# Second feed-forward layer of a decoder step: each product as three rounded matmul passes of 138 columns, weights and operands split on the chip

## The chip, the cores and the metric

The program runs on the 8 NeuronCores of one Trainium2 chip. Every core runs the same instructions on its own data, and no core waits for another. The metric is the device time of the slowest core in microseconds. The kernel before took 1051.22 us, the median of 3 runs (1050.37 to 1052.03).

## The reference

One decoder layer for a prompt of 1024 tokens and 8 samples of 8 tokens, D_MODEL = 1024, D_FF = 2816, all float32:

```python
def swiglu(x, wi, wo):
    g, u = jnp.split(x @ wi, 2, axis=-1)
    return (jax.nn.silu(g) * u) @ wo

x = layer_norm(DEEPNORM_ALPHA * x + 0.5 * swiglu(x, ffn_wi[0], ffn_wo[0]), ln_g[0], ln_b[0])
# one projection of x; sliding-window attention, retention, gates
x = layer_norm(DEEPNORM_ALPHA * x + merged @ w_o, ln_g[1], ln_b[1])
x = layer_norm(DEEPNORM_ALPHA * x + 0.5 * swiglu(x, ffn_wi[1], ffn_wo[1]), ln_g[2], ln_b[2])
```

The change concerns the last of these lines, the second feed-forward layer.

## The kernel before, in words

Each core takes one 128-token tile of the prompt as its own rows and 10 sample rows. The first feed-forward layer and the keys of the retention are computed for all tiles that precede the own one, up to about 740 us of the profiled execution. There the operands stand as rounded float32 pairs: a high half that ScalarE writes by a copy into the rounded type, and a low half that VectorE makes by subtracting it. One product is then three matmul passes of 512 columns (`three`, lines 1515 to 1520), each one instruction.

From about 742 us on the core works on its own 138 columns (128 own rows and 10 sample rows, `W2`). This part is a list of blocks, `BLOCKS`: for each block of 128 output columns, `gemm(n)` (line 1699) multiplies 8 weight tiles of 128x128 (22 in the down blocks) by the transposed activations and sums them in one of three PSUM banks, `bank(n % 3)`. The weights come in units of 8 tiles (512 KB) through nine slots, `w_slot`; SP issues the load of unit u when the block that last used unit u - 9 has ended (`load_unit`). A product here is a single plain float32 matmul at line 1726:

```python
ins = mm(bank(n % 3, n=width), w_slot[u % SLOTS][:, place * P:(place + 1) * P],
         rhs[:, k * pitch + col:k * pitch + col + width], start=k == 0, stop=k == depth - 1)
```

The order is written out by hand in `own_rows_order()` (lines 115 to 137), and every engine walks the same list `ORDER`. Around the change it is: eight output-projection blocks `o`, each followed by a transpose of the last result and its residual on VectorE (`OT`); the last own state and the sample state (`SO`); the second layer norm (`LN`, 0), in which VectorE normalizes y, TensorE transposes it, and ScalarE and VectorE write the normalized and scaled rows to `x2T`; the state update `SU`, 1 on VectorE; then 22 pairs of a gate block `g` (ScalarE applies silu into `sg`) and an up block `u` (VectorE multiplies into `hT`), and 8 down blocks `d`, each with `OT`. `AFF` after the third up block applies the layer norm's scale and shift to the rows y on VectorE; the residuals of the down blocks need them. The last layer norm and the stores end the program.

A wait names a semaphore and a count; an engine works its instructions in order, so what stands behind a waiting instruction waits too.

Of the kernel before, what the change touches and what calls it, by code (L numbers as in the profile page):

```python
# [96 lines left out]
NUNITS = TILE0[-1] // UNIT  # L97
SLOTS = 9
# [15 lines left out]

def own_rows_order():
# [10 lines left out]
    for n, (kind, i) in enumerate(BLOCKS):  # L126
        if kind == "g" and i == 0:
            out += [("OT", KT - 1), ("SO", 0), ("LN", 0), ("SU", 1)]
# [6 lines left out]
        if (kind, i) == ("u", 2):  # L135
            out.append(("AFF", 0))
# [27 lines left out]
def hybrid_layer(nc, w, c, o):  # L164

    with ExitStack() as ctx:
# [28 lines left out]
        def fr(ap):  # L195
# [94 lines left out]
        x2T = at("x2T", 34 * K, KT * W2)  # L290
        hT = at("hT", 66 * K, NJ * W2)
# [4 lines left out]
        x_loaded = [sem(f"x_loaded{t}") for t in range(NT)]  # L296
# [40 lines left out]
            sem(n) for n in ("x2t_done", "x2_act", "x2_dve", "x2_rows", "y_ready")]  # L337
        out_stored, y_stored = sem("out_stored"), sem("y_stored")
# [80 lines left out]

        def wait_read(eng, n):  # L420

            mine, count = read_count(n)
            eng.wait_ge(dve_read if mine else act_read, count)
# [19 lines left out]
        def _(sp):  # L443
            def load_x(t):
                sp.dma_start(y_tile(t), w["x_rows"][t * P:(t + 1) * P, :]).then_inc(x_loaded[t], 16)
# [57 lines left out]
            def load_unit(u):  # L503
# [46 lines left out]
        def _(pool):  # L550
# [68 lines left out]
            for kind, i in ORDER:  # L619
# [20 lines left out]
                elif kind == "LN":  # L640
# [3 lines left out]
                    if i == 0:  # L644
                        pool.wait_ge(m_ready, KT)
                        rows_to_all(2, ln_g3, ln_b3, ln3_rows)

        @block.scalar
        def _(act):
# [8 lines left out]
            def copy(dst, src, sem_=None):  # L658
# [3 lines left out]
                return ins  # L662

# [152 lines left out]
            for kind, i in ORDER:  # L816
                if kind == "B":
                    what, j = BLOCKS[i]
                    width, _ = block_rows(i)
                    src = bank(i % 3, n=width)  # L820
                    if what in ON_DVE:
# [23 lines left out]
                    elif what == "g":  # L845
                        if j >= 2:
                            wait_read(act, NUMBER["u", j - 2])
                        nc.scalar.activation(sg[j % 2][:], src, ACT.Silu).then_inc(act_read, 1)
                elif kind == "VT":
# [69 lines left out]
                elif kind == "LN":  # L919
                    if i == 0:  # L920
                        act.wait_ge(x2t_done, 1)
                        for k in range(KT // 2):
                            nc.scalar.activation(x2T[:, k * W2:k * W2 + P], ps[:, 3 * BANK + k * P:3 * BANK + (k + 1) * P], ACT.Identity,  # L923
                                                 bias=ln_cols[:, KT + k:KT + k + 1], scale=ln_cols[:, k:k + 1]).then_inc(x2_act, 1)

        @block.vector
        def _(dve):
# [184 lines left out]
            def c11_to_y(i):  # L1112
                dve.wait_ge(x_loaded[i], 16)
# [7 lines left out]
            def u_to_c21(i):  # L1121
                dve.wait_ge(x_loaded[i + 4], 16)
                y_add(i + 4, 0, ALPHA, part(u_sum, i))

            def p3_to_c22(i):
                dve.wait_ge(x_loaded[i + 4], 16)
# [237 lines left out]
            for kind, i in ORDER:  # L1364
                if kind == "B":
# [701 lines left out]
```

## Time and profile before

| | |
|---|---|
| median of the timed runs | 1051.22 us |
| profiled execution, its own time | 1049.02 us |
| span of its slowest core (4) | 1047.4 us |
| spans of the 8 cores | 1040.8 to 1047.4 us |
| TensorE busy | 1017.3 us (97%) |
| VectorE, ScalarE, GpSimd busy | 615.4, 306.1, 50.8 us |
| second feed-forward layer on TensorE | from 908.8 to 1036.5 us |
| mean granted TensorE clock | 0.991 to 0.997 on the 8 cores |

The profiled execution lies 2.2 us below the median. PE is TensorE's matmul stream and PEld its stream of weight loads, which overlap. Busy time of a group is the sum of its records where records of other groups stand between them; records of matmuls are longer than the distance from one to the next, since they are pipelined. So the cost of a pass is read from how many start in a stretch, not from its mean length.

### The profile page before, as it was taken

To read this page: it belongs to the slowest core of one execution; us is meant where nothing else is said; L and a number is where in the kernel's file an instruction comes from. 1 tells how busy PE (TensorE), PEld (TensorE's weight loads), DVE (VectorE), ACT (ScalarE), POOL (GpSimd) and SP (SyncE) were. 2 spreads that over 40 slices of the span, in tenths; PEclk is the share of its full clock that TensorE was granted. 3 is DMA by queue.
4 is the path that set the end of the run, shared out by engine and by line. 5 is a ranking of instruction groups with operands and counts; after the bars stand their busy time and mean duration, and the time that the engine had idled before them with its cause. 6 is when DMAs were issued, how large, how long until landed. Compare 5 with 4: busy or idle time off the path is not lost.

```text
span 1047.4 us, 15768 instructions; the slowest of 8 cores (1040.8 to 1047.4 us)
## 1 busy us (share of the span) xinstructions
PE 1017.3 (97%) x5637; PEld 881.5 (84%) x5637; DVE 615.4 (59%) x871; ACT 306.1 (29%) x491; POOL 50.8 (5%) x96
## 2 busy tenths in 40 slices
PE   5899999999999999999999999999999999999996
PEld 4688888888888888878888788878999899899995
DVE  3998666766757757657897798883016403520013
ACT  4532222232232222344444444241322610200000
POOL 0020000000000000000000010000201000100000
PEclk9999999999999999999999999999999999999998
DMA  7234332342242330599958443410447568698862
GB/s 233 91 101 142 110 112 90 101 130 92 83 149 70 112 120 31 173 273 279 290 148 226 133 138 98 161 41 1 149 144 242 173 225 281 222 306 280 281 235 74
DMA packets 73456, 165.99 MB, mean 158 GB/s; under 512 B 6616, under 2 KB 30390, under 8 KB 71968
## 3 DMA queue, kind: packets, MB, share of 16 engines
q1 hardware_dynamic: 66516, 136.90, 42.3%
q0 software_dynamic: 6720, 28.02, 7.8%
q8 instruction: 47, 0.77, 0.3%
q14 instruction: 29, 0.24, 0.1%
q10 hardware_dynamic: 144, 0.07, 0.0%
HBM read 142.49 MB, written 22.72 MB: 158 GB/s over the span
## 4 chain that ended last, share of the span: by engine, by line
PE 92%; DVE 3%; DMA 2%; issue 2%; ACT 1%; DVEq 0%; SPq 0%; POOL 0%; ACTq 0%; POOLq 0%
PE ps L1726 24%; PE ps L1518 21%; PE ps L1520 21%; PE ps L1519 21%; PE ps L1523 2%; PE ps L1724 1%; DMA b_raw<-in_ffn_wo 1%; DMA b<-in_x_cols 1%; DVE xc_lo L964 1%; DVE x_s L974 0%; DVE u_lo L979 0%; ACT xc_hi L659 0%; DVE y L942 0%; PE ps L1796 0%; ACT u_hi L659 0%
## 5 line engine op out<-in xcount | busy, mean ns | idle before, releaser
L1518 PE MATMUL ps<-xc_hi,u_hi 128*128 128x512 f32 x616 | 241.9, 393 | 16.2 <-DVE xc_lo L964 12.7
L1519 PE MATMUL ps<-xc_lo,u_hi 128*128 128x512 f32 x616 | 241.2, 392 | 0.0
L1520 PE MATMUL ps<-xc_hi,u_lo 128*128 128x512 f32 x616 | 241.1, 391 | 0.0
L1518 PEld LDWEIGHTS ps<-xc_hi,u_hi 128*128 128x128 f32 x616 | 116.7, 189 | 41.4 <-issue 17.0
L1520 PEld LDWEIGHTS ps<-xc_hi,u_lo 128*128 128x128 f32 x616 | 116.6, 189 | 24.5
L1519 PEld LDWEIGHTS ps<-xc_lo,u_hi 128*128 128x128 f32 x616 | 116.8, 190 | 24.1
L1518 PE MATMUL ps<-b_hi,h_hi 128*128 128x512 f32 x308 | 120.5, 391 | 1.5 <-ACT u_sum L659 0.7
L1520 PE MATMUL ps<-b_hi,h_lo 128*128 128x512 f32 x308 | 119.9, 389 | 0.0
L1519 PE MATMUL ps<-b_lo,h_hi 128*128 128x512 f32 x308 | 119.8, 389 | 0.0
L1726 PE MATMUL ps<-x,w_slot 128*128 128x138 f32 (+2 forms) x672 | 97.9, 289 | 0.0
L1726 PEld LDWEIGHTS ps<-x,w_slot 128*128 128x128 f32 x672 | 86.8, 190 | 3.0 <-issue 1.6
L1726 PE MATMUL ps<-x2T,w_slot 128*128 128x138 f32 x704 | 84.8, 283 | 0.5 <-ACT x2T L923 0.5
L1726 PEld LDWEIGHTS ps<-x2T,w_slot 128*128 128x128 f32 x704 | 84.6, 192 | 0.7 <-issue 0.7
L659 ACT ACTIVATE h_hi<-h_raw 128x512 fp32r<-128x512 f32 x77 | 48.7, 633 | 120.2 <-PE ps L1520 74.2
L659 ACT ACTIVATE u_hi<-wa 128x1024 fp32r<-128x1024 f32 x43 | 45.5, 1058 | 130.5 <-PE ps L1520 117.0
L979 DVE TENSOR_TENSOR u_lo<-wa,u_hi 128x1024 fp32r<-128x1024 f32 x43 | 52.5, 1220 | 45.0 <-ACT u_hi L659 44.9
L1518 PEld LDWEIGHTS ps<-b_hi,h_hi 128*128 128x128 f32 x308 | 57.8, 188 | 14.7 <-issue 3.0
L1012 DVE TENSOR_TENSOR h_lo<-h_raw,h_hi 128x512 fp32r<-128x512 f32 x77 | 52.8, 686 | 26.3 <-ACT b_hi L659 26.3
L1520 PEld LDWEIGHTS ps<-b_hi,h_lo 128*128 128x128 f32 x308 | 57.8, 188 | 12.2
L1519 PEld LDWEIGHTS ps<-b_lo,h_hi 128*128 128x128 f32 x308 | 57.8, 188 | 11.9
L659 ACT ACTIVATE u_hi<-ws 128x1024 fp32r<-128x1024 f32 x32 | 33.9, 1060 | 113.2 <-PE ps L1520 100.7
L942 DVE SCALAR_TENSOR_TENSOR hT<-sg,ps 128x138 f32<-128x138 f32 x22 | 6.6, 298 | 70.2 <-PE ps L1726 70.2
(289 smaller groups left out, 1281.1 us busy)
## 6 DMA issues: line engine op xcount, KB each, us to landing
w_slot<-in_w_own SPq DMA_DIRECT2D x128, 512.0 KB, 5.0
wa<-in_ffn_wi SPq DMA_DIRECT2D x44, 512.0 KB, 5.1
h_raw<-h_spill SPq DMA_DIRECT2D x77, 256.0 KB, 4.2
h_spill<-tm POOLq DMA_DIRECT2D x11, 1024.0 KB, 5.6
b_raw<-in_ffn_wo SPq DMA_DIRECT2D x33, 256.0 KB, 5.7
h_spill<-u_h POOLq DMA_DIRECT2D x11, 512.0 KB, 4.1
b_t<-in_ffn_wo SPq DMA_DIRECT2D x22, 256.0 KB, 6.2
b<-in_x_cols SPq DMA_DIRECT2D x8, 512.0 KB, 11.7
```

What stands on the lines that cost most here:

```text
L659: ins = nc.scalar.activation(dst, src, ACT.Copy)
L942: return nc.vector.scalar_tensor_tensor(out=out, in0=in0, scalar=scalar, in1=in1, op0=op0, op1=op1)
L964: tt(piece(xc_lo[i], p), piece(x_block[i], p), fr(piece(xc_hi[i], p)), ALU.subtract).then_inc(xb_lo, 1)
L979: tt(u_lo[s][:], w_src(g, i)[:], fr(u_hi[s][:]), ALU.subtract).then_inc(u_dve, 1)
L1012: tt(h_lo[s][:], h_raw[raw][:], fr(h_hi[s][:]), ALU.subtract)
L1518: mm(out, a_hi, b_hi, start=first, stop=False, skip_group_check=onto)
L1519: mm(out, a_hi, b_lo, start=False, stop=False, skip_group_check=onto)
L1520: return mm(out, a_lo, b_hi, start=False, stop=last, skip_group_check=onto)
L1523: return nc.tensor.transpose(out, src, ident[0:rows, 0:rows])
L1724: mm(bank(rot_bank(j), n=P), kxT[k][:, h * DK:(h + 1) * DK], w_slot[u % SLOTS][:, place * P:(place + 1) * P], start=k == 0, stop=k == dept ...
L1726: ins = mm(bank(n % 3, n=width), w_slot[u % SLOTS][:, place * P:(place + 1) * P], rhs[:, k * pitch + col:k * pitch + col + width], start=k ...
```

## The change

The blocks g, u and d (`ROUNDED`) no longer use the plain matmul. For each weight tile k of a block TensorE issues three matmuls on rounded operands: low weight half by high operand half (`low_weight`), then high weight half by high and by low operand half (`high_weight`). For this

- every weight unit of the layer is split when it is six units ahead of its use (`SPLIT` in the order): ScalarE copies the raw 128x1024 slot to `w2_hi`, VectorE subtracts to `w2_lo`; there are six pairs of them. The first four splits stand in the output-projection blocks 3 to 6, the next two between the layer norm and the sample state's update;
- `x2T` is also written as high and low halves, `x2T_both`, and `hT` gives way to `hT_both`, written by way of two small buffers `h_new`;
- the first gate and up blocks are issued together: all their low-weight matmuls, then all high-weight ones (`rounded`);
- a slot is reloaded when its low half is made (`w2_lo_ready`), no longer when its block has ended;
- the scale and shift of y (`AFF`) move from VectorE to GpSimd, behind the layer norm's row loads;
- the loads of x_rows count on the semaphores of x_cols.

```diff
+ROUNDED = ("g", "u", "d")
+UNITS0 = TILE0[NUMBER["g", 0]] // UNIT
+SPLITS = 6
+EARLY_SPLITS = 4
...
+def splits_after(n):
+
+    return [v for v in range(SPLITS, NUNITS - UNITS0) if unit_user(UNITS0 + v - SPLITS) == n]
...
-            out += [("OT", KT - 1), ("SO", 0), ("LN", 0), ("SU", 1)]
+            out += [("OT", KT - 1), ("SO", 0), ("LN", 0)] + [("SPLIT", v) for v in range(EARLY_SPLITS, SPLITS)] + [("SU", 1)]
...
-        if (kind, i) == ("u", 2):
-            out.append(("AFF", 0))
+        if kind == "o" and 3 <= i < 3 + EARLY_SPLITS:
+            out.append(("SPLIT", i - 3))
+        out += [("SPLIT", v) for v in splits_after(n)]
...
+                elif u >= SLOTS + UNITS0:
+                    sp.wait_ge(w2_lo_ready, u - SLOTS - UNITS0 + 1)
...
+                        pool.wait_ge(ln2_rows, 32)
+                        pool.wait_ge(x2t_done, 3)
+                        for rows, yt in ((P, y_tile(OWN)), (SQ, y[0:SQ, 0:D])):
+                            link(nc.gpsimd.tensor_tensor(yt, yt, ln_g[0:rows, :], ALU.mult))
+                            nc.gpsimd.tensor_tensor(yt, yt, ln_b[0:rows, :], ALU.add).then_inc(x2_rows, 1)
...
+                    if what == "u":
+                        wait_read(act, i)
+                        copy(hT_both[:, 2 * j * W2:(2 * j + 1) * W2], h_new[j % 2][:], hT_act)
+                        continue
...
+                elif kind == "SPLIT":
+                    act.wait_ge(w_loaded[(UNITS0 + i) % SLOTS], 16 * ((UNITS0 + i) // SLOTS + 1))
+                    if i >= SPLITS:
+                        act.wait_ge(blk_done, unit_user(UNITS0 + i - SPLITS) + 1)
+                    elif i == 0:
+                        act.wait_ge(out_stored, 16 * (2 + 2 + 2 * SB + 1))
+                    copy(w2_hi[i % SPLITS][:], split_raw(i)[:], w2_hi_ready)
...
+                            x2_hi(k)
+                        act.wait_ge(x2_dve, 1)
+                        copy(hi_of(x2T_both, KT, P, W2), cut(x2T, KT, P, W2), x2_act)
+                        act.wait_ge(x2_dve, 2)
+                        for k in range(KT // 2, KT):
+                            x2_hi(k)
...
-                        stt(hT[:, cols], sg[j % 2][:], 0.5, src, ALU.mult, ALU.mult).then_inc(dve_read, 1)
+                        if j >= 2:
+                            dve.wait_ge(hT_act, j - 1)
+                            dve.wait_ge(hT_dve, j - 1)
+                        stt(h_new[j % 2][:], sg[j % 2][:], 0.5, src, ALU.mult, ALU.mult).then_inc(dve_read, 1)
+                        dve.wait_ge(hT_act, j + 1)
+                        wait_read(dve, i)
+                        h0 = 2 * j * W2
+                        tt(hT_both[:, h0 + W2:h0 + 2 * W2], h_new[j % 2][:], fr(hT_both[:, h0:h0 + W2]), ALU.subtract).then_inc(hT_dve, 1)
+                elif kind == "SPLIT":
+                    dve.wait_ge(w2_hi_ready, i + 1)
+                    tt(w2_lo[i % SPLITS][:], split_raw(i)[:], fr(w2_hi[i % SPLITS][:]), ALU.subtract).then_inc(w2_lo_ready, 1)
...
+                    dve.wait_ge(x2_act, KT // 2)
+                    for k in range(KT // 2):
+                        ins = x2_plain(k)
+                    link(ins)
+                    dve.wait_ge(x2_act, KT // 2 + 1)
+                    x2_low(0)
+                    dve.wait_ge(x2_act, KT + 1)
+                    dve.wait_ge(x2_dve, 2)
+                    x2_low(KT // 2)
...
+            def low_weight(n, k, first):
+
+                v, ws = w2_tile(n, k)
+                both = x2T_both if BLOCKS[n][0] != "d" else hT_both
+                pe.wait_ge(w2_lo_ready, v + 1)
+                mm(bank(n % 3, n=W2), w2_lo[v % SPLITS][:, ws], both[:, 2 * k * W2:(2 * k + 1) * W2], start=first, stop=False)
+
+            def high_weight(n, k, last):
+
+                v, ws = w2_tile(n, k)
+                both = x2T_both if BLOCKS[n][0] != "d" else hT_both
+                w = w2_hi[v % SPLITS][:, ws]
+                mm(bank(n % 3, n=W2), w, both[:, 2 * k * W2:(2 * k + 1) * W2], start=False, stop=False)
+                ins = mm(bank(n % 3, n=W2), w, both[:, (2 * k + 1) * W2:2 * (k + 1) * W2], start=False, stop=last)
+                if last:
+                    ins.then_inc(blk_done, 1)
...
+                if kind == "g" and j == 0:
+                    pe.wait_ge(state_out, 2)
+                    wait_read(pe, n - 2)
+                    half = KT // 2
+                    for k0 in (0, half):
+                        pe.wait_ge(x2_act, half + 1 if k0 == 0 else KT + 1)
+                        for b in (n, n + 1):
+                            for k in range(k0, k0 + half):
+                                low_weight(b, k, k == 0)
...
+                for k in range(depth):
+                    if kind == "d" and j and k == depth // 2:
+                        rows_out(j - 1 + KT)
+                    if kind == "d" and j == 0:
+                        pe.wait_ge(hT_act, k + 1)
+                        pe.wait_ge(hT_dve, k + 1)
+                    low_weight(n, k, k == 0)
+                    high_weight(n, k, k == depth - 1)
```

TensorE at the layer's entrance, from the last state products on (k_own, k_m), through the transposes of y, to the first products of the gate block. Before:

```order
L1760 MATMUL ps<-v_own,k_own 128x256 x4
L1732 MATMUL ps<-v_smp,k_m 128x256 x4
L1523 MATMUL ps<-ident,y 128x128 [waits hat_own]
L1523 MATMUL ps<-ident,y 128x128 x3
L1523 MATMUL ps<-ident,y 128x10 [waits hat_smp]
L1523 MATMUL ps<-ident,y 128x10 x7
L1523 MATMUL ps<-ident,y 128x128 [waits hat_own]
L1523 MATMUL ps<-ident,y 128x128 x3
L1726 MATMUL ps<-x2T,w_slot 128x138 [waits act_read,state_out,x2_dve,x2_act,w_loaded8]
L1726 MATMUL ps<-x2T,w_slot 128x138 [waits x2_act] x3
L1726 MATMUL ps<-x2T,w_slot 128x138 [waits x2_dve] x4
L1726 MATMUL ps<-x2T,w_slot 128x138 [waits act_read,w_loaded0]
```

The same place now, from the last four transposes on:

```order
L1596 MATMUL ps<-ident,y 128x128 x3
L1765 MATMUL ps<-x2T_both,w_lo 128x138 [waits act_read,state_out,x2_act,w2_lo_ready]
L1765 MATMUL ps<-x2T_both,w_lo 128x138 [waits w2_lo_ready] x7
L1765 MATMUL ps<-x2T_both,w_lo 128x138 [waits x2_act,w2_lo_ready]
L1765 MATMUL ps<-x2T_both,w_lo 128x138 [waits w2_lo_ready] x7
L1772 MATMUL ps<-x2T_both,w_hi 128x138 [waits x2_dve]
L1773 MATMUL ps<-x2T_both,w_hi 128x138
```

Two blocks of eight plain matmuls have become 16 low-weight matmuls and then 32 high-weight ones; further on each tile is three matmuls in a row (lines 1765, 1772, 1773).

VectorE at the same place, from the writing of x2T to the states. Before:

```order
L1485 TENSOR_TENSOR x2T<-ps,ln_cols 128x8x10 [waits x2t_done]
L1486 TENSOR_TENSOR x2T<-x2T,ln_cols 128x8x10 [waits dve_step]
L1489 TENSOR_SCALAR x2T<-ps,ln_cols 128x128 [waits x2t_done]
L1489 TENSOR_SCALAR x2T<-ps,ln_cols 128x128 x3
L942 SCALAR_TENSOR_TENSOR st<-st,ps 128x256 [waits su_done]
L942 SCALAR_TENSOR_TENSOR st<-st,ps 128x256 x3
```

Now:

```order
L1549 TENSOR_SCALAR x2T<-ps,ln_cols 128x128 [waits x2t_done]
L1549 TENSOR_SCALAR x2T<-ps,ln_cols 128x128 x3
L1549 TENSOR_SCALAR x2T<-ps,ln_cols 128x128 [waits x2_act]
L1549 TENSOR_SCALAR x2T<-ps,ln_cols 128x128 x3
L1554 TENSOR_TENSOR x2T_both<-x2T,x2T_both 128x4x138 [waits dve_step,x2_act]
L1554 TENSOR_TENSOR x2T_both<-x2T,x2T_both 128x4x138 [waits x2_act,x2_dve]
L1442 TENSOR_TENSOR w_lo<-w_slot,w_hi 128x1024 [waits w2_hi_ready] x2
L992 SCALAR_TENSOR_TENSOR st<-st,ps 128x256 [waits su_done]
L992 SCALAR_TENSOR_TENSOR st<-st,ps 128x256 x3
```

Four more writes of x2T, two subtractions and two weight splits stand ahead of the sample state `st`, for which the second gate block waits.

## Rows read from the trace of the kernel before

**Rows 1.** The page: busy time of engines, granted clock in 40 slices

```profile
PE 1017.3 (97%) x5637; PEld 881.5 (84%) x5637; DVE 615.4 (59%) x871; ACT 306.1 (29%) x491; POOL 50.8 (5%) x96
...
PEclk9999999999999999999999999999999999999998
```

**Rows 2.** Stretches: length, busy (x count) of PE, PEld, DVE, ACT, POOL, PEclk, DMA

```profile
909.00:993.00 84.00, 84.00 (x701) 84.00 (x702) 14.38 (x36) 7.60 (x23) 1.55 (x2) 0.98 0.87 280
...
993.00:1036.50 43.50, 43.50 (x372) 43.33 (x370) 6.94 (x29) 2.01 (x7) 0.00 (x0) 1.00 0.53 187
...
1036.50:1047.00 10.50, 0.60 (x4) 0.15 (x2) 6.85 (x13) 0.29 (x1) 0.72 (x1) 0.75 0.16 54
```

**Rows 3.** Chain of waits: start us, length us, engine and line, x records

```profile
907.17 1.52 ACT x2T L923 x4
...
908.84 92.58 PE ps L1726 x770
...
1001.63 5.19 PE ps L1726 x44
```

**Rows 4.** Groups by shape, this layer: busy us, mean ns, idle before

```profile
L1726 PE MATMUL ps<-x2T,w_slot 128*128 128x138 f32 x704 | 84.8, 283 | 0.5 <-ACT x2T L923 0.5
...
L1726 PEld LDWEIGHTS ps<-x2T,w_slot 128*128 128x128 f32 x704 | 84.6, 192 | 0.7 <-issue 0.7
...
L1726 PE MATMUL ps<-hT,w_slot 128*128 128x138 f32 x352 | 42.8, 280 | 0.0
```

**Rows 5.** Rounded passes of the first layer: groups of weight loads, a stretch

```profile
L1518 PEld LDWEIGHTS ps<-xc_hi,u_hi 128*128 128x128 f32 x616 | 116.7, 189 | 41.4 <-issue 17.0
...
L1519 PEld LDWEIGHTS ps<-xc_lo,u_hi 128*128 128x128 f32 x616 | 116.8, 190 | 24.1
...
500.00:540.00 40.00, 39.98 (x177) 32.81 (x176) 36.52 (x60) 19.33 (x35) 0.00 (x0) 1.00 0.78 243
```

**Rows 6.** Weight loads of other widths by group, four in time order

```profile
L1523 PEld LDWEIGHTS ps<-ident,y 128*128 128x128 f32 x72 | 8.1, 140 | 2.6 <-issue 2.0
...
L1896 PEld LDWEIGHTS ps<-probT_s,vc 128*64 128x64 f32 x8 | 0.6, 136 | 0.1
...
L1818 PEld LDWEIGHTS ps<-qrT,kT 128*16 128x16 f32 x8 | 0.3, 93 | 0.0
...
844.17 0.31 PEld L1896 LDWEIGHTS ps<-probT_s,vc 128*64 128x64 f32 x4
```

**Rows 7.** Stretch of plain narrow passes of 128 and 144 columns

```profile
745.00:772.00 27.00, 27.00 (x234) 26.89 (x233) 0.00 (x0) 6.09 (x26) 3.41 (x6) 1.00 0.64 199
```

**Rows 8.** Stretches at the layer's entrance and behind it

```profile
908.80:912.00 3.20, 3.16 (x14) 3.19 (x15) 3.20 (x11) 0.00 (x0) 0.24 (x1) 0.50 0.49 191
...
915.00:993.00 78.00, 78.00 (x664) 78.00 (x664) 10.58 (x24) 6.03 (x21) 0.00 (x0) 1.00 0.89 288
```

**Rows 9.** Groups: rounding copy, subtraction, the steps that make h

```profile
L659 ACT ACTIVATE u_hi<-ws 128x1024 fp32r<-128x1024 f32 x32 | 33.9, 1060 | 113.2 <-PE ps L1520 100.7
...
L979 DVE TENSOR_TENSOR u_lo<-wa,u_hi 128x1024 fp32r<-128x1024 f32 x43 | 52.5, 1220 | 45.0 <-ACT u_hi L659 44.9
...
L942 DVE SCALAR_TENSOR_TENSOR hT<-sg,ps 128x138 f32<-128x138 f32 x22 | 6.6, 298 | 70.2 <-PE ps L1726 70.2
...
L848 ACT ACTIVATE sg<-ps 128x138 f32<-128x138 f32 x22 | 6.3, 287 | 72.3 <-PE ps L1726 72.3
```

**Rows 10.** VectorE in time order: start us, length us, what, idle before it

```profile
898.59 0.47 DVE L942 SCALAR_TENSOR_TENSOR y<-y,ps 10x128 f32<-10x128 f32 x2 [1.06 <-PE ps L1523]
...
907.89 0.24 DVE L1485 TENSOR_TENSOR x2T<-ps,ln_cols 128x80 f32<-128x80 f32 x1 [0.43 <-PE ps L1523]
...
908.48 1.36 DVE L1489 TENSOR_SCALAR x2T<-ps,ln_cols 128x128 f32<-128x128 f32 x4
...
909.76 1.40 DVE L942 SCALAR_TENSOR_TENSOR st<-st,ps 128x256 f32<-128x256 f32 x4
```

**Rows 11.** DMA issues from 909 to 993 us: KB each, median us to landing

```profile
w_slot<-in_w_own SPq DMA_DIRECT2D x43, 512.0 KB, 5.5
```

More of the change, by code:

```diff
@@ L337, in hybrid_layer @@
             sem(n) for n in ("x2t_done", "x2_act", "x2_dve", "x2_rows", "y_ready")]
+        w2_hi_ready, w2_lo_ready, hT_act, hT_dve = [sem(n) for n in ("w2_hi_ready", "w2_lo_ready", "hT_act", "hT_dve")]
         out_stored, y_stored = sem("out_stored"), sem("y_stored")
@@ L418, in softmax_of, with hi_of, lo_of, split_raw @@
             return GQ * SQ, HKV, P + SR, prob_s[0:GQ * SQ, :]
+        def hi_of(t, n, w0, w1):
+            return t[:].rearrange("p (k a c) -> p k a c", k=n, a=2)[:, :, 0, w0:w1]
+        def lo_of(t, n, w0, w1):
+            return t[:].rearrange("p (k a c) -> p k a c", k=n, a=2)[:, :, 1, w0:w1]
+        def split_raw(v):
+            return w_slot[(UNITS0 + v) % SLOTS]
         def wait_read(eng, n):
@@ L444, in load_x @@
             def load_x(t):
-                sp.dma_start(y_tile(t), w["x_rows"][t * P:(t + 1) * P, :]).then_inc(x_loaded[t], 16)
+                sp.dma_start(y_tile(t), w["x_rows"][t * P:(t + 1) * P, :]).then_inc(x_in[t // PIECES][t % PIECES], 16)
             def load_block(b, dst):
@@ L662, in copy, with x2_hi @@
                 return ins
+            def x2_hi(k):
+                nc.scalar.activation(x2T_both[:, 2 * k * W2:2 * k * W2 + P], ps[:, 3 * BANK + k * P:3 * BANK + (k + 1) * P], ACT.Identity,
+                                     bias=ln_cols[:, KT + k:KT + k + 1], scale=ln_cols[:, k:k + 1]).then_inc(x2_act, 1)
             def xT_evac(t):
@@ new lines, in high_weight, with rounded @@
+            def high_weight(n, k, last):
[6 more added lines that the diff above has]
+                    ins.then_inc(blk_done, 1)
+            def rounded(n):
+                kind, j = BLOCKS[n]
+                if kind == "u" and j == 0:
+                    return
+                if kind == "g" and j == 0:
[7 more added lines that the diff above has]
+                                low_weight(b, k, k == 0)
+                    for k0 in (0, half):
+                        pe.wait_ge(x2_dve, 3 if k0 == 0 else 4)
+                        for b in (n, n + 1):
+                            for k in range(k0, k0 + half):
+                                high_weight(b, k, k == KT - 1)
+                    return
+                depth = DEPTH.get(kind, KT)
+                for k in range(depth):
[6 more added lines that the diff above has]
+                    high_weight(n, k, k == depth - 1)
@@ L1697, in gemm @@
                     pe.wait_ge(oa_ready, 2)
-                elif (kind, j) == ("g", 0):
-                    pe.wait_ge(state_out, 2)
-                    pe.wait_ge(x2_dve, 1)
                 elif (kind, j) == ("g", 1):
                     pe.wait_ge(st_ready, 2)
+                if kind in ROUNDED:
+                    rounded(n)
+                    return
                 depth = DEPTH.get(kind, KT)
                 for k in range(depth):
-                    if kind in ("o", "d") and j and k == depth // 2:
-                        rows_out(j - 1 + (KT if kind == "d" else 0))
-                    if (kind, j) == ("g", 0):
-                        if k < KT // 2:
-                            pe.wait_ge(x2_act, k + 1)
-                        else:
-                            pe.wait_ge(x2_dve, k - KT // 2 + 2)
-                    elif (kind, j) == ("vr", 0):
+                    if kind == "o" and j and k == depth // 2:
+                        rows_out(j - 1)
+                    if (kind, j) == ("vr", 0):
                         pe.wait_ge(kx_ready, max(k + 1, 4))
@@ L1716, in gemm @@
                         pe.wait_ge(m_ready, k + 1)
-                    elif (kind, j) == ("d", 0):
-                        wait_read(pe, NUMBER["u", k])
                     u, place = divmod(TILE0[n] + k, UNIT)
```

39 lines of the change are left out of this document (23 added, 16 removed).

## The prediction

> **What bounds the kernel now.** I read the page first: TensorE is busy for 1017.3 of the 1047.4 us span [rows 1]. Then the stretches of the second feed-forward layer: from 909 to 993 us (gate and up blocks) and from 993 to 1036.5 us (down blocks) the matmuls fill the stretch to the last hundredth, VectorE works 14.38 and 6.94 us of them, ScalarE 7.60 and 2.01 us [rows 2]. Then the chain of waits: 92.58 us of it from 908.84 us on are this layer's matmuls in one piece, and each down block follows as 44 passes in 5.19 us [rows 3]. So the layer is bound by TensorE alone, and whatever a product costs there is paid 528 times (22 gate and 22 up blocks of 8 products, 8 down blocks of 22).
>
> What is a product now? One plain float32 matmul runs as two passes: 352 products of gate and up are 704 records, each with a weight load of its own [rows 4]. A pass costs 5.19 us / 44 = 118 ns [rows 3], a product 236 ns. 138 columns in 115 ns would be two cycles of 2.4 GHz for each column; the granted clock is 1.00 there [rows 8].
>
> **The products themselves, the large term.** The change replaces two plain passes by three rounded ones (low weight by high operand, high weight by high operand, high weight by low operand). 528 x 3 = 1584 passes stand where 1056 stood. The trace has no rounded pass of 138 columns, so its price is bounded by what it has.
>
> Streaming: the first layer's rounded passes of 512 columns follow each other at 40 us / 177 = 226 ns [rows 5]. That is one cycle a column (213 ns) and 13 ns. For 138 columns the same gives 57.5 + 13 = 71 ns.
>
> Weight load: each rounded pass has its own, even where two passes in a row use the same weights (lines 1518 and 1519 both take u_hi, 616 loads each) [rows 5]. At 512 columns the load lies under the streaming and costs nothing. At 71 ns it can no longer hide if it is longer. How long does it occupy the engine? The records of a load last 93, 136 and 189 ns at 16, 64 and 128 columns of plain operands [rows 4, 6]: about 0.83 ns for each column between the last two, two cycles, on top of a fixed latency that overlaps with the next. Where the matmul behind it is short, that slope can be seen as a real period: four loads of 64 columns, with 8 to 32 columns streamed, take 0.31 us, so (310 - 136) / 3 = 58 ns each, 53 for 64 columns at two cycles and 5 more [rows 6]. For 128 columns I get 107 + 5 = 112 ns. The transposes load 128 columns in records of 140 ns only [rows 6], so a load at one cycle a column exists, but not for ordinary products. And the rounded loads? 189 and 190 ns with 512 columns streamed [rows 5], the same as the plain ones: they are not the cheap kind. From above: narrow plain passes of 128 and 144 columns run at 27.0 us / 234 = 115 ns on the mean, with one load each [rows 7], so a load occupies no more than that.
>
> The pass is the longer of streaming (71) and load (112): I take 112 ns. A product is then 336 ns instead of 236, and 528 x 100 ns = 52.8 us more. Bounds of the load-bound pass: 107 ns (no overhead at all) gives 321 and +44.9 us; 122 ns (the load and the 13 ns that rounded passes show above their columns) gives 366 and +68.6 us. Beyond the mechanism: 71 ns if loads hide after all (213 a product, -12.1 us), and far above if narrow rounded passes stream slowly (below).
>
> A rule of the Trainium skill stands against this reading. Its page "TensorE: Matmul & The Clock Gate", section on weight-path modes, says that a fast weight load is on for 128 weights whenever the input type is not FP32, and a rounded operand might count as such; the load would then be hidden and the sum would go by 71 ns. The trace speaks against it, with 189 ns for the rounded load beside 192 for the plain one [rows 4, 5].
>
> **What the splitting engines must supply.** Each 512 KB unit of weights (8 products) now needs a rounding copy on ScalarE and a subtraction on VectorE. The first layer does both on 128x1024: 1060 and 1220 ns [rows 9]. For two blocks (gate and up) VectorE has 2 x 1.22 + 0.30 for h and about 0.30 for its low half = 3.04 us; ScalarE 2 x 1.06 + 0.29 + 0.29 = 2.70 us. TensorE needs 16 x 336 ns = 5.4 us for the same two blocks. Both are hidden with room. If the pass were 71 ns, TensorE would need 3.4 us and VectorE, with some waits between its steps, would just about keep up. In the output projection four splits come early: VectorE idles 1.06 us in each block [rows 10] and gets 1.22 more. It falls some 0.2 us behind four times, but TensorE only needs the residual of two blocks earlier, and the last block has no split. I count nothing. Should this cover go, it costs under 1 us.
>
> **DMA.** A slot is now reloaded as soon as its low half has been taken, six units ahead of use, instead of when the block has ended; the 43 loads in this stretch landed in 5.5 us [rows 11]. Demand falls from one unit in 1.9 us to one in 2.7 us. Nothing is lost. SP's later stores are queued behind the same loads as before.
>
> **The entrance to the layer.** Before, TensorE began at 908.84 us, after ScalarE's four copies (907.17 and 1.52 us) [rows 3, 10], and ran 14 passes at a granted clock of 0.50 until 912 us [rows 8]. 18 passes were left of the first two blocks, 2.1 us, so they ended at 914.1 us. Now ScalarE does four high halves (to 908.7), the sample columns (to 909.1), and waits for VectorE's plain columns 4 to 7 (to 909.8 as before) before it does the other four (to 911.4). VectorE adds four plain columns (four in 1.36 us, to 911.2) and two subtractions of 552 elements, near 0.7 us each, to 912.7. TensorE: 8 low-weight passes from 909.1 at half clock (1.8 us), a wait, 8 more from 911.4 to about 912.6, then 32 at 112 ns to 916.2. Behind the subtractions VectorE has splits 4 and 5 (2.4 us, to 915.1) and only then the sample state (1.40 us [rows 10]), for which the second gate block waits: 916.5 us. That is 2.4 us later than before, of which 16 x 100 ns = 1.6 us is already in the large term. I add 1 us; 0 if the engines are prompter, 4 if the sparser start leaves the clock at 0.50 for longer.
>
> **At nothing.** The four affine operations on y leave VectorE (1.2 us each, hidden) for GpSimd, whose next user is the residual of the first down block, some 100 us later; its two state stores wait behind them, and nobody waits for those until the end. The semaphore of x_rows is renamed. The low halves of h for the first down block are 0.9 us of work behind the last up block, and their product is the 22nd of that block, 7 us in. The tail after the last matmul (10.5 us [rows 2]) is unchanged.
>
> **Sum.** 52.8 + 1.0 = 53.8 us. The profiled execution took 1049.0 us (1047.4 span and 1.6 around it), so it would come to 1102.8. It lies 2.2 us under the median of the timed runs, 1051.2; from that, 1105.0 us, or 5% more.
>
> **Rivals.**
> 1. The load hides, faster. If a rounded load of 128 columns occupies one cycle a column, as the transposes' do, a pass is 71 ns and the layer shrinks by 12.1 us, with the entrance -11.1: 1040 us. For it: a cheap load exists. Against: the 189 ns of the rounded loads [rows 5]. It decides from a load under 79 ns on, where three passes equal the 236 ns of now. VectorE (3.04 us and waits against 3.4) and DMA (a unit in 1.7 us instead of 1.9 at 288 GB/s [rows 8]) would then be near their limits too.
> 2. Partly hidden. If successive loads overlap one another for part of their way, the pass lies between 71 and 112 ns; halfway, at 92, a product is 276 ns and the sum 1051.2 + 21.1 + 1.0 = 1073. The 58 ns for only 64 columns [rows 6] speaks against it. The same page of the Trainium skill, section on the issue gap, has 81 ns for a stream of load and matmul pairs at 128 columns; by that the time would be 1056.
> 3. The array streams in only 57.5 of 112 ns, and the clock falls. The half clock appears here right after the sparse stretch ahead of the layer [rows 8]; in dense stretches it is 1.00. At half clock a pass is 224 ns, a product 672, and 528 x 436 ns = +230 us: 1282. No row shows a half-filled stretch of that length, so I can't exclude it.
> 4. A narrow rounded pass streams slower than a wide one. At the plain pass's two cycles a column it is 118 ns, 354 a product, +62.3 and 1: 1114.5, inside my range. At four cycles (the two plain passes' time in one) it is 236, a product 708, +249: 1301. Nothing in the rows for it but that rounded passes were only run at 512 columns.
>
> **How the numbers follow.** Load-bound pass, with rival 4's mild form in it: 0.80. Rival 1: 0.10. Rival 2: 0.03. Rival 3 and the severe form of 4: 0.07. The forecast is the likeliest, 1105 us. Its own bounds are 1096 (107 ns, entrance 0) to 1124 (122 ns, entrance 4); I take 1091 to 1128 for 8 in 10, some us wider than the bounds since the 5 ns of overhead and the entrance are estimates. Reaching rival 1 or 3 would add far more than they hold. Faster by over 0.2% (about what a measurement of this kernel can tell from no change): rival 1, 0.09 with a little off for its weak forms; within 0.2%: 0.02; slower: 0.89.
>
> **What would show it.** Right: passes of 138 columns at 107 to 115 ns, PEld records still 189 ns and following each other without a gap, no wait of TensorE on ScalarE or VectorE between 917 us and the last block, a down block (66 passes and two transposes) near 7.6 us, second blocks starting near 916.5 us, granted clock 1.00 after 912 us. Wrong: passes near 70 ns or near 230 ns; a clock of 0.50 over the layer; TensorE idle before w_lo, which would mean that the splits bind.

## The result and the profile after

The changed kernel takes 1269.11 us (median of four runs, 1268.86 to 1270.24) against 1051.6 us before. The ratio is 1.2073, with a 95% interval of 1.2052 to 1.2094: 217.5 us, or 21%, slower. The forecast was 1105.0 us with a range of 1091 to 1128, so it had the sign right and missed the size by 164 us. Ratios, and the time of x_aff, leave out executions in which the cores of one die ran at a lower clock than the others for long (one of x_fill's four, at 1279.26 us, for instance).

The page of the changed kernel, the lines that answer to [rows 1]: the span, the busy time of the engines, and the granted clock of TensorE in 40 slices of 31.7 us.

```profile
span 1267.7 us, 17792 instructions; the slowest of 8 cores (1263.4 to 1267.7 us)
...
PE 1231.1 (97%) x6165; PEld 1093.6 (86%) x6165; DVE 705.1 (56%) x961; ACT 377.4 (30%) x584; POOL 60.9 (5%) x100
...
PEclk9999999999999999999999999999855555555555
```

TensorE is as busy as before, 97%. The page before has 9s in 39 of its 40 slices; here the last eleven are 5s behind one 8. The clock was not lost in one place and regained: on every one of the eight cores it falls to 0.50 between 908 and 911 us and stays there to the end, 357 to 361 us. It falls ahead of the first rounded pass of the layer or within 0.4 us behind it (on core 4, the one shown here, at 910.4 us, with the first rounded pass at 912.25 us). Before, six of the eight cores fell at the same place, between the state products and the layer's first pass (901 to 909 us, since the cores are not in step), and were back at 1.00 after 3.4 us, one of them after 6.8. So the fall is not the work of the new passes. What is new is that the clock does not come back. Stretches of the same kernel show the layer (length, then busy time and count for PE, PEld, DVE, ACT, POOL, then PEclk, DMA share, GB/s). They answer to [rows 2, 8].

```profile
845.00:905.00 60.00, 59.31 (x506) 58.71 (x505) 18.89 (x56) 9.19 (x24) 0.00 (x0) 1.00 0.83 258
...
909.00:912.00 3.00, 2.48 (x16) 1.87 (x16) 1.93 (x5) 1.77 (x5) 1.57 (x2) 0.73 1.07 254
912.00:960.00 48.00, 44.46 (x205) 43.99 (x206) 26.49 (x36) 14.67 (x23) 11.78 (x6) 0.50 0.52 171
960.00:1060.00 100.00, 100.00 (x471) 100.00 (x471) 29.47 (x38) 23.69 (x38) 0.00 (x0) 0.50 0.31 105
...
1160.00:1254.00 94.00, 94.00 (x445) 93.44 (x445) 23.07 (x42) 15.06 (x20) 0.00 (x0) 0.50 0.11 39
```

From 960 us on TensorE never waits (100.00 of 100.00 us), VectorE and ScalarE are idle for two thirds and more, and DMA is slack. So neither the splits nor the weights bind: the passes themselves are slow. 100 us / 471 is 212 ns a pass, a product 637 ns instead of 236. The groups say the same (busy us, mean ns of one, idle before), and answer to [rows 4].

```profile
L1772 PE MATMUL ps<-x2T_both,w_hi 128*128 128x138 f32 x352 | 146.1, 415 | 0.5 <-DVE x2T_both L1554 0.5
L1765 PE MATMUL ps<-x2T_both,w_lo 128*128 128x138 f32 x352 | 143.4, 415 | 3.1 <-DVE st L992 1.7
...
L1765 PEld LDWEIGHTS ps<-x2T_both,w_lo 128*128 128x128 f32 x352 | 115.4, 333 | 3.8 <-issue 3.8
```

A weight load that lasted 192 ns lasts 333, and a matmul 415 instead of 283. Both stretch, which a wait would not do and a halved clock does. Three lines of 352 records in gate and up, three of 176 in down: 1584 passes x 212 ns = 336 us, where 1056 passes took 125 us. That is +211 of the 217.5 us.

### The profile page after: what moved, and what is told of

It is laid out like the page before. It is cut to its first block, busy times and chain, and to the rows that moved or that the text cites. A ratio compares the mean times of both kernels' runs of the same rounds, so it can differ in the third digit from the quotient of the medians.

```text
span 1267.7 us, 17792 instructions; the slowest of 8 cores (1263.4 to 1267.7 us)
## 1 busy us (share of the span) xinstructions
PE 1231.1 (97%) x6165; PEld 1093.6 (86%) x6165; DVE 705.1 (56%) x961; ACT 377.4 (30%) x584; POOL 60.9 (5%) x100
## 4 chain that ended last, share of the span: by engine, by line
PE 90%; DVE 4%; DMA 3%; issue 2%; ACT 1%; DVEq 0%; SPq 0%; POOL 0%; ACTq 0%; POOLq 0%
PE ps L1591 17%; PE ps L1593 17%; PE ps L1592 17%; PE ps L1841 9%; PE ps L1773 9%; PE ps L1772 9%; PE ps L1765 9%; DMA b_raw<-in_ffn_wo 2%; PE ps L1596 2%; PE ps L1839 1%; DMA b<-in_x_cols 1%; DVE xc_lo L1014 0%; DVE y L992 0%; DVE w_lo L1442 0%; DVE x_s L1024 0%
## 5 line engine op out<-in xcount | busy, mean ns | idle before, releaser
L1442 DVE TENSOR_TENSOR w_lo<-w_slot,w_hi 128x1024 fp32r<-128x1024 f32 x66 | 82.1, 1256 | 130.1 <-ACT w_hi L690 130.1
L1772 PE MATMUL ps<-x2T_both,w_hi 128*128 128x138 f32 x352 | 146.1, 415 | 0.5 <-DVE x2T_both L1554 0.5
L1765 PE MATMUL ps<-x2T_both,w_lo 128*128 128x138 f32 x352 | 143.4, 415 | 3.1 <-DVE st L992 1.7
L1773 PE MATMUL ps<-x2T_both,w_hi 128*128 128x138 f32 x352 | 146.1, 415 | 0.0
L1765 PEld LDWEIGHTS ps<-x2T_both,w_lo 128*128 128x128 f32 x352 | 115.4, 333 | 3.8 <-issue 3.8
L1772 PEld LDWEIGHTS ps<-x2T_both,w_hi 128*128 128x128 f32 x352 | 117.2, 333 | 0.6 <-issue 0.6
L1773 PEld LDWEIGHTS ps<-x2T_both,w_hi 128*128 128x128 f32 x352 | 117.2, 333 | 0.0
L1765 PE MATMUL ps<-hT_both,w_lo 128*128 128x138 f32 x176 | 73.4, 417 | 0.0
```

What stands on the lines that cost most here:

```text
L1442: tt(w2_lo[i % SPLITS][:], split_raw(i)[:], fr(w2_hi[i % SPLITS][:]), ALU.subtract).then_inc(w2_lo_ready, 1)
L1765: mm(bank(n % 3, n=W2), w2_lo[v % SPLITS][:, ws], both[:, 2 * k * W2:(2 * k + 1) * W2], start=first, stop=False)
L1772: mm(bank(n % 3, n=W2), w, both[:, 2 * k * W2:(2 * k + 1) * W2], start=False, stop=False)
L1773: ins = mm(bank(n % 3, n=W2), w, both[:, (2 * k + 1) * W2:2 * (k + 1) * W2], start=False, stop=last)
```

## The experiments

The first question was whether the slow passes come from their own kind (rounded, narrow) or from the clock, and whether the clock depends on the stream or on how the stream is entered. The diffs are against the changed kernel, but for b_fill. Each shows the lines that matter. `mode(n)` picks what a block issues: "three" is the change, "plain" one float32 matmul for each weight tile, "wide" three rounded ones of 256 columns.

**x_plain: the splits, waits and entrance of the change, plain products.**

```diff
 def low_weight(n, k, first):
     pe.wait_ge(w2_lo_ready, v + 1)
+    if mode(n) == "plain":
+        return
...
 def high_weight(n, k, last):
+    if mode(n) == "plain":
+        ins = mm(bank(n % 3, n=W2), fr(w), fr(both[:, c:c + W2]), start=k == 0, stop=last)
```

> The changed kernel with everything as it is (splits, waits, slots, GpSimd's share), but each weight tile of g, u and d is one plain float32 matmul of the high weight half by the high operand half, so the low halves are made and not used. All theories: the clock is back at 1.00 within some us of the layer's entrance and stays, since this is the pass stream of the kernel before; the layer costs 528 x 236 ns again. What is left above 1051.6 us is the entrance alone: in the changed kernel the sample state's update came at 924.8 us instead of 909.8, so I expect 1051.6 + 12 = 1064 us (1060 to 1068). If it stays far above that, the splits or the waits bind, and not the passes.

Measured: 1066.67 us, ratio 1.0159 (1.0141 to 1.0177). Everything but the products costs 15 to 16 us. The clock is at 0.50 for 10 to 14 us around the entrance (some cores have another 3.4 us a little later) and then 1.00 to the tail. A stretch of its layer, columns as above:

```profile
950.00:1010.00 60.00, 59.18 (x480) 57.10 (x479) 42.34 (x60) 35.60 (x60) 0.00 (x0) 1.00 0.82 261
```

480 passes in 60 us are 125 ns each instead of 118. Two blocks take 4.0 us instead of 3.8, and that is the period of VectorE, whose pair of splits comes again after 4.03 us (at 960.46 and 964.49 us). So the splits bind a little here: VectorE's two splits, its two steps for h and the waits on ScalarE between them take 4.03 us, where the prediction counted 3.04 us "with some waits". 21 pairs of blocks x 0.24 us are 5 of the 15 to 16 us; they are a cost of this kernel alone, since three passes at 111 ns (5.3 us for two blocks) leave VectorE more time. The other 10 or so are the entrance.

**x_down and x_up: the rounded products in the down blocks alone, or in the gate and up blocks alone.**

```diff
 x_down:
+    return "three" if kind == "d" else "plain"
 x_up:
+    return "plain" if kind == "d" else "three"
```

> Gate and up blocks plain as in the other run (low halves not used), down blocks with their three rounded passes. Theory A (the stream of load-bound passes of 138 columns is itself too thin to hold the full clock): the down blocks start at 1.00, the clock falls to 0.50 within some us and stays; 176 products at 636 ns instead of 236, +70 us: 1134 us. Theory B (the clock was lost at the sparse entrance and the thin stream only can't raise it again): it stays at 1.00 through the down blocks, a pass takes 106 ns, a product 318, +14 us: 1078 us.

> Gate and up blocks with three rounded passes, down blocks plain (low halves not used). Theories A and B: the clock is 0.50 from the entrance to the last up block, 352 products at 636 ns, +141 us, and comes back to 1.00 with the first plain down block: 1051.6 + 12 + 141 = 1205 us. Theory C (the clock fell for another reason, such as the power of all engines together, or gets stuck once down): it stays at 0.50 in the down blocks too, and a plain product costs 472 ns there: 1246 us.

x_down took 1081.63 us, 1.0299 (1.0281 to 1.0317); x_up took 1197.77 us, 1.1398 (1.1375 to 1.142). The pages differ in the clock. x_down, then x_up:

```profile
PEclk9999999999999999999999999999999998999998
```

```profile
PEclk9999999999999999999999999999996555555588
```

And the same narrow rounded passes in a stretch of each. x_down, its down blocks:

```profile
1015.00:1065.00 50.00, 50.00 (x452) 49.87 (x451) 24.13 (x40) 17.25 (x23) 0.00 (x0) 1.00 0.29 93
```

x_up, its gate and up blocks, and then its plain down blocks:

```profile
960.00:1060.00 100.00, 100.00 (x470) 100.00 (x471) 29.00 (x38) 23.70 (x38) 0.00 (x0) 0.50 0.32 106
...
1150.00:1185.00 35.00, 35.00 (x301) 34.85 (x300) 24.34 (x44) 15.35 (x21) 0.00 (x0) 1.00 0.33 107
```

50 us / 452 = 111 ns in x_down, 100 / 470 = 213 ns in x_up. (x_down is 15 us above x_plain, 85 ns for each of 176 products and not 97, because x_plain's down blocks are slowed by their splits: 327 passes in the 40 us from 1010 us on, 122 ns.) The same kind of pass, TensorE full in both, and the granted clock decides. In x_down the plain blocks ahead had brought the clock to 1.00, and eight rounded down blocks, some 60 us, did not lose it. In x_up it was 0.50 for 232 to 236 us, nearly all of them rounded passes, and came back with the first plain blocks. So it is not the stream of narrow rounded passes that lowers the clock: that stream is entered at half clock and does not raise it. The theory by which such passes are slow of themselves falls, and so do the one by which they cannot hold the clock (1134 us was expected of x_down for it) and the one by which the clock stays down once it is down (1246 us for x_up).

**x_wide and x_kick: 256 columns streamed by each rounded pass from the second gate block on (x_wide), or in the gate and up blocks 1 to 3 alone (x_kick).** The columns beyond 138 go to a part of the bank that nobody reads.

```diff
+    mm(bank(n % 3, n=width), w, both[:, c:c + width], start=False, stop=False)   # width 256 where mode is "wide"
...
 x_wide:
+    return "three" if (kind, j) in (("g", 0), ("u", 0)) else "wide"
 x_kick:
+    return "wide" if kind != "d" and j in (1, 2, 3) else "three"
```

> The changed kernel, but from the second gate block on each rounded pass streams 256 columns instead of 138; the extra columns land in unused columns of the bank and are not read, the result is that of the changed kernel. Theories A and B: the array streams for the whole of the load (107 ns), the clock rises to 1.00, and a pass takes 107 to 120 ns: the kernel gets faster by more work. 1584 x 115 = 182 us against 125 before, with the entrance 1051.6 + 57 + 12 = 1121 us (1108 to 1130), against 1269 of the changed kernel. Theory C: 0.50, a pass of 213 ns or more, 1270 us. If narrow rounded passes were slow by their width and the load not the bound, this run would also show it: its pass would then not be longer than the 106 ns that the narrow one comes to at full clock.

> The changed kernel with the wide (256-column) passes only in six blocks, gate and up 1 to 3, right behind the entrance; all other blocks have the 138-column passes of the changed kernel, and the result is the same. Theory B (the thin stream can't raise the clock but holds it once raised): the six blocks bring it to 1.00, and it stays there over the following 150 us of thin stream; a narrow pass takes 111 ns as in the down blocks of the run with plain gate and up blocks. From the all-wide run, 1122.4 us, less some 1390 passes x 6 ns: 1114 us. Theory A' (the thin stream holds it only for a time, longer than the 56 us seen so far): the clock falls again somewhere behind, 1130 to 1240 us.

x_wide took 1122.41 us, 1.0689 (1.0668 to 1.071); x_kick took 1113.79 us, 1.0602 (1.0587 to 1.0617). Streaming almost twice the columns takes 147 us off the changed kernel's time; doing it in six blocks of 52 takes 155 off. x_wide, then x_kick, where the blocks from 1000 us on are the narrow ones of the change:

```profile
1000.00:1030.00 30.00, 30.00 (x256) 30.00 (x255) 15.94 (x22) 12.99 (x22) 0.00 (x0) 1.00 0.60 190
```

```profile
1000.00:1030.00 30.00, 30.00 (x271) 30.00 (x271) 17.48 (x23) 13.69 (x23) 0.00 (x0) 1.00 0.64 194
...
1045.00:1096.00 51.00, 51.00 (x461) 50.88 (x460) 24.12 (x40) 17.25 (x23) 0.00 (x0) 1.00 0.25 82
```

117 ns a pass with 256 columns, 111 with 138. In x_kick every core was at 0.50 for 17 to 21 us around the entrance and then at 1.00 for 174 us, about 150 of them with narrow passes. This is the changed kernel's layer with its clock kept, and it shows what the products cost by themselves.

**x_half: is a pass at full clock bound by its load?** This is x_kick with down blocks that load 64 of the 128 weight columns, and so leave out half of the layer's output.

```diff
+    rows = 64 if BLOCKS[n][0] == "d" else P
+    w = w2_hi[v % SPLITS][:, ws.start:ws.start + rows]
```

> The run with six wide blocks, but in the down blocks each rounded pass loads only 64 of the 128 weight columns (the other half of the output is left out); it still streams 138 columns. If the load is what bounds a narrow rounded pass, its 107 ns become 53 and the pass falls from 111 ns to what the streaming costs, 58 to 71 ns: 528 passes x 40 to 53 ns = 21 to 28 us less than 1113.8 us, so 1086 to 1093 us. If the pass is bound by something else (its streaming in the rounded type, or the issue of its instructions), it stays at 111 ns and 1114 us.

Measured: 1094.29 us, 1.04 (1.0374 to 1.0425). Its down blocks:

```profile
1045.00:1070.00 25.00, 24.94 (x348) 23.89 (x347) 18.60 (x29) 13.74 (x18) 0.00 (x0) 1.00 0.59 187
```

25 us / 348 = 72 ns a pass with the same 138 columns streamed, against 111. So the load was the bound at 128 columns. 528 passes x 39 ns = 21 us, and 19.5 us came, 1 us short of the expected range.

**x_aff and x_kick_aff: the four operations on y back on VectorE, behind the block u 4.** x_aff is the changed kernel with this edit, x_kick_aff is x_kick with it.

```diff
-                            link(nc.gpsimd.tensor_tensor(yt, yt, ln_g[0:rows, :], ALU.mult))
-                            nc.gpsimd.tensor_tensor(yt, yt, ln_b[0:rows, :], ALU.add).then_inc(x2_rows, 1)
...
+        if (kind, i) == ("u", 4):
+            out.append(("AFF", 0))
```

> The changed kernel with nothing but AFF back on VectorE behind the fifth up block. The entrance gets 6 us shorter, but stays sparse and at half clock; theory B says that the thin stream can't raise the clock whether the entrance is 12 or 18 us long: 0.50 to the end, 1269 - 6 = 1263 us. If the clock were lost by the length of the stall that GpSimd causes, it would come back here: near 1105 us.

> As the run with six wide blocks, and the scale and shift of y (AFF) are back on VectorE, behind the fifth up block instead of on GpSimd at the entrance. Theory: GpSimd's four operations on y slowed VectorE's subtractions there (two of 552 elements in 5.49 us, two weight splits in 4.51 us instead of 2.44), and that delays the sample state's update, for which the second gate block waits, by some 6 us: 1108 us. If VectorE is slow there for another reason (its input in the rounded type, ScalarE beside it), nothing changes: 1114 us.

The changed kernel in time order (start us, length us, engine, line, operation, count, idle before it):

```profile
914.64 2.36 POOL L677 TENSOR_TENSOR y<-y,ln_b 128x1024 f32<-128x1024 f32 x1
914.91 5.49 DVE L1554 TENSOR_TENSOR x2T_both<-x2T,x2T_both 128x552 fp32r<-128x552 f32 x2 [0.17 <-DVE x2T L1549]
...
916.96 2.85 POOL L676 TENSOR_TENSOR y<-y,ln_g 10x1024 f32<-10x1024 f32 x1
...
919.95 2.66 POOL L677 TENSOR_TENSOR y<-y,ln_b 10x1024 f32<-10x1024 f32 x1
...
920.33 4.51 DVE L1442 TENSOR_TENSOR w_lo<-w_slot,w_hi 128x1024 fp32r<-128x1024 f32 x2
...
924.75 1.40 DVE L992 SCALAR_TENSOR_TENSOR st<-st,ps 128x256 f32<-128x256 f32 x4
```

The same operations in x_kick_aff, where GpSimd has nothing to do there:

```profile
912.44 1.38 DVE L1551 TENSOR_TENSOR x2T_both<-x2T,x2T_both 128x552 fp32r<-128x552 f32 x2 [0.17 <-DVE x2T L1546]
913.74 2.35 DVE L1439 TENSOR_TENSOR w_lo<-w_slot,w_hi 128x1024 fp32r<-128x1024 f32 x2
916.01 1.41 DVE L989 SCALAR_TENSOR_TENSOR st<-st,ps 128x256 f32<-128x256 f32 x4
```

The two subtractions take 5.49 us beside GpSimd and 1.38 us alone; the two splits 4.51 and 2.35. The pattern is that of turns: GpSimd's operations end at 917.00, 919.81 and 922.61 us, and the two subtractions, which the chain of waits has ending at 917.52 and 920.40, each end about 0.55 us behind one of these. `st`, for which the second gate block waits, is done 6.3 us later for it (5.49 - 1.38 and 4.51 - 2.35 us). The Trainium skill's page "SBUF — State Buffer", section "SBUF: two separate sides", says that a VectorE operation with two SBUF inputs and a GpSimd operation that reads SBUF lock each other out for a whole instruction; the trace agrees, with 5.49 against 1.38 us.

In the kernel's time it is worth less than the 6 us expected: x_kick_aff took 1110.16 us, 1.0567 (1.0552 to 1.0582), 3.6 us less than x_kick, since TensorE's own 32 high-weight passes run at half clock there (32 x 0.213 us from 914.80 us on) and end at 921.6 us, against 924.66 us for the start of the second gate block in x_kick. x_aff took 1265.39 us, 1.2045 (1.2026 to 1.2064), 3 to 4 us less than the changed kernel, with the clock at 0.50 for 354 to 358 us on all cores. Its stretch that answers to the changed kernel's:

```profile
960.00:1060.00 100.00, 100.00 (x470) 100.00 (x470) 34.52 (x44) 24.98 (x40) 0.00 (x0) 0.50 0.31 105
```

An entrance that is shorter by that much does not bring the clock back.

**x_fill: no wide block at all; the waits of the entrance filled.** x_aff with 33 more matmuls of the identity by itself, 128 columns, into a free bank, at the places where TensorE waits: behind the state products, the transposes, and each half of the low-weight passes, and ahead of the second gate block. The layer's own passes are those of the change.

```diff
+    def fill(count):
+        for _ in range(count):
+            mm(bank(6, n=P), ident[:], ident[:], start=True, stop=True)
...
+                    pe.wait_ge(res_ready, KT)
+                    fill(3)
...
+                        fill(1 if half == 0 else 5)
...
+                        fill(8)    # behind each half of the low-weight passes
...
+                    fill(8)        # ahead of the second gate block
```

> The changed kernel with all its narrow passes, AFF on VectorE behind the fifth up block, and plain 128-column matmuls of the identity into an unused bank in TensorE's gaps at the entrance (three behind the sample state, one and five behind the transposes, eight behind each group of low-weight passes, eight ahead of the second gate block): 33 in all. Theory B: if they keep the clock at 1.00 through the entrance, the thin stream holds it to the end without any wide block: 1110 us, the time of the kernel with wide blocks, less 6 x 8 x 3 x 6 ns and the doubled passes of its entrance: 1103 to 1110. If only some cores keep it, the slowest decides: 1266 us, and the others' spans show near 1105.

Measured: 1111.13 us, 1.0554 (1.0528 to 1.058): 158 us less than the changed kernel, for 66 useless passes (two for each plain matmul) of some 8 us, and 1 us above the expected range. Against x_aff, which differs only by the filling and a wait ahead of its first three, it is 154 us less. Its entrance and its narrow blocks:

```profile
900.00:925.00 25.00, 24.31 (x199) 22.90 (x198) 20.62 (x52) 11.88 (x23) 4.22 (x5) 1.00 0.87 281
925.00:1000.00 75.00, 75.00 (x674) 75.00 (x674) 46.89 (x61) 35.60 (x57) 0.00 (x0) 1.00 0.64 204
```

In this profile the clock is 1.00 through the entrance and on every core stays there until the tail, with narrow passes at 75 us / 674 = 111 ns. This was the test of the explanation: leave the stream alone, change only how it is entered.

**b_fill: the same filling in the kernel before.** Seven such matmuls (3 behind the sample's state products, 1 and 3 behind the transposes), and ahead of the first three a wait for the last residual (`res_ready`), as in x_fill.

> The kernel before with seven extra 128-column matmuls of the identity by itself into an unused bank, in TensorE's gaps around the second layer norm (three behind the sample state, one and three behind the transposes). Before, five or six of the eight cores fell to 0.50 for 3.4 us at the layer's entrance, which doubles 14 passes (1.7 us). If denser gaps keep the clock, the slow cores gain up to 1.7 us: 1049.5 us, ratio 0.998 to 1.000. If the gaps are not what decides, the fillers cost up to 0.5 us: 1051.5 us.

Measured: ratio 0.9992 (0.9979 to 1.0005), no difference that can be told. Its entrance:

```profile
900.00:912.00 12.00, 11.31 (x83) 9.93 (x82) 6.34 (x22) 3.29 (x9) 2.67 (x3) 1.00 0.70 208
```

In its profile no core falls to 0.50 at the entrance, where six of eight did before. That agrees with x_fill, as far as one profile of each kernel can show it, and the few us at half clock were worth nothing measurable there: before, the clock was back after 3.4 us on five of the six cores and after 6.8 us on the sixth. No version here beats the kernel before.

## Why the prediction missed

**The step that failed is the granted clock.** The large term was worked out at 1.00 behind 912 us, because the kernel before recovers there after 3.2 us [rows 8]. That recovery belonged to the plain passes that followed. The change takes the plain passes away, and the rounded passes of 138 columns do not raise the clock again in 357 us. Every pass then costs 212 ns, not 111: 1584 x 101 = 160 us. From runs: 1269.1 - 1113.8 (x_kick) = 155 us, 1269.1 - 1111.1 (x_fill) = 158 us. The change also makes the entrance sparser behind the fall (TensorE busy 3.85 of the 5 us from 910 us on), which the prediction named as its risk and priced at 4 us at most; but x_plain has the same splits and waits there and is back at 1.00 after 10 to 14 us. Rival 3 had nearly this size (1282 us, its pass 224 ns for the 212 measured) and shared a chance of 0.07 with rival 4's severe form. It had the half clock right, but not how it comes about: by it the stream of narrow passes lets the clock fall, and in x_down and x_kick such a stream held a clock of 1.00 for 60 and 150 us. The question to ask was not whether the new stream is too thin but what raises the clock after a gap; the forecast answered it from rows of another instruction. The Trainium skill's page "TensorE: Matmul & The Clock Gate", section "What's actually happening", puts it as "the default state is throttled, and activity releases the throttle". That agrees with x_up's plain down blocks. By it alone the changed kernel would be at 1.00 behind 960 us, since the trace has TensorE busy for 100.00 of 100.00 us there; it stood at 0.50, and the measurement decides.

**The price of a pass was right.** Forecast 112 ns from the load (bounds 107 to 122); measured 111 in x_down, x_kick and x_fill, and 72 with half of the weight columns loaded. A product is 333 ns for the forecast 336, and 528 x (333 - 236) = 51 us for 52.8. At full clock the PEld records are 192 ns, as before; the 58 ns estimated for a load of 64 columns [rows 6] lies under the 71 ns estimated for streaming 138, which is what x_half's 72 shows. Rivals 1 and 2 fall with it: behind 138 columns a load of 128 is not hidden. The rule that the prediction weighed, of a fast weight load for 128 weights of every type but FP32 (the Trainium skill's page "TensorE: Matmul & The Clock Gate", section "Weight-path perf modes"), is not borne out for these rounded operands: x_half gains 39 ns a pass, which a hidden load would not give.

**The entrance was mis-sized.** 1.0 us was put down (0 to 4). From GpSimd's `ln_rs` to the second gate block it took 18.6 us (907.90 to 926.50) against about 9.2 before (904.92 to 914.1). The chain of waits of the changed kernel there, start and length in us:

```profile
907.90 0.73 POOL ln_rs L669
...
917.52 2.88 DVE x2T_both L1554
920.40 4.43 DVE w_lo L1442 x2
924.83 1.33 DVE st L992 x4
926.17 0.33 issue
926.50 0.45 PE ps L1765
```

Of the 9.4 us more, 1.6 are in the large term, so it was 7.8 on this path, and x_kick's 1113.8 - 1051.6 - 51 leaves 11, with 1 us for its wide passes in it. On the path stand VectorE's two subtractions and two splits, 10.0 us for a forecast of 3.8. The 32 high-weight passes at half clock (6.8 us instead of 3.6) run beside them; they set the start of the second gate block where VectorE is quicker, as in x_kick_aff.

**"At nothing" failed for the four operations on y.** They were priced by who waits for them, and nobody does. What they do to a neighbour was left out: about 6 us on VectorE, 3.6 us in x_kick's time and 3 to 4 in the changed kernel's. Splitting, DMA and the early splits were at nothing, as forecast: the output-projection blocks keep their period of 2.1 us, and from 960 us on the layer has no wait on the splits.

**The sum as it should have been:** 1051.6 + 51 (products at full clock) + 8 to 11 (entrance) = 1111 to 1114, beside x_fill's 1111.1 and x_kick's 1113.8, and then 155 to 158 for the clock. The first part lies in the forecast's range. Rival 4's mild form (118 ns) is not seen.

What stays open: how little would have kept the clock. x_fill put 33 matmuls in at once and moved y's operations too; which of its places were needed, and whether these or fewer would do in every execution, was not tried. Nor was it tried how few wide blocks would do, or whether another form of the high-weight passes would raise the clock from inside the layer. And why a pass that is bound by its load holds a clock of 1.00 but does not bring it back is not shown by these runs.

## What to carry to other kernels

When a change replaces the instructions that follow a gap of TensorE, look at the granted clock on both sides of the gap, and treat the recovery as a property of those instructions, not of the place. Where a stage is slow with TensorE 100% busy and its weight loads are longer than elsewhere, read the clock column first; a few useless matmuls in the gap, or a few wider passes behind it, are a cheap test of it. And before an operation is moved to an idle engine, see what runs on its neighbour at that moment, not only who waits for it.

## What the runs showed of the hardware

- **Narrow rounded passes kept the clock but did not raise it.** With loads of 128 columns and 138 streamed, they ran at 1.00 for about 150 us in x_kick and through the whole layer in x_fill, and at 0.50 for 357 us in the changed kernel. With plain passes of the same shape (x_plain, x_up's down blocks) and rounded ones of 256 columns (x_wide, x_kick) the clock went back to 1.00.
- **Rounded passes at full clock:** 111 ns for 138 columns, 117 for 256, 226 for 512 [rows 5]; 72 ns for 138 columns with 64 weight columns loaded. At half clock 212 ns.
- **GpSimd and VectorE in turns:** two subtractions of 128x552 took 5.49 us beside GpSimd's operations and 1.38 alone, while a VectorE operation that reads PSUM (`x2T`, eight in 2.64 us) took as long beside GpSimd as in x_kick_aff without it (2.65 us).
